# Two more attention heads mixed with split values, and panels that take their high products first

**Profile.** The page is one execution under the profiler, slowest core; times in us unless marked ns, Lnnn a source line. Parts: engine busy times, 40 slices in busy tenths (PEclk is TensorE's granted clock), DMA queues, the critical chain, the costliest instruction groups (busy, mean ns, idle before and its releaser), DMA issues.

```text
span 950.5 us, 13952 instructions
## 1 busy us (share of the span) xinstructions
PE 943.2 (99%) x5400; PEld 826.7 (87%) x5400; DVE 665.9 (70%) x857; ACT 536.3 (56%) x691; POOL 62.3 (7%) x95
## 2 busy tenths in 40 slices
PE   9999999999999999999999999999999999999997
PEld 8999988888888888898888888999888898888886
DVE  7888869876655565688666666878887586665665
ACT  7687688535444444474454445679674465444544
POOL 1200000002000000022221000100100020000000
PEclk9999999999999999999999999999999999999999
DMA  9785335553756555547666655545435555655541
GB/s 304 227 244 168 110 123 182 199 178 118 273 181 197 199 177 184 187 160 243 207 207 204 201 177 177 181 137 170 133 133 178 177 192 185 220 178 183 194 153 44
DMA packets 119471, 173.14 MB, mean 182 GB/s; under 512 B 3168, under 2 KB 91488, under 8 KB 119424
## 3 DMA queue, kind: packets, MB, share of 16 engines
q1 hardware_dynamic: 117904, 168.41, 54.9%
q0 software_dynamic: 1376, 3.81, 1.4%
q10 hardware_dynamic: 144, 0.26, 0.1%
HBM read 171.42 MB, written 1.05 MB: 181 GB/s over the span
## 4 chain that ended last, share of the span: by engine, by line
PE 99%; DVE 0%; ACT 0%; issue 0%
PE pair L726 22%; PE pair L729 11%; PE acc L695 10%; PE acc L697 10%; PE acc L696 10%; PE pair L695 6%; PE pair L697 6%; PE pair L696 6%; PE pair L713 2%; PE pair L717 2%; PE pair L714 2%; PE acc L1065 1%; PE pair L923 1%; PE acc L1214 1%; PE acc L853 1%; PE pair L871 1%
## 5 line engine op out<-in xcount | busy, mean ns | idle before, releaser
L726 PE MATMUL pair<-actp,wh 128*128 128x512 f32 x912 | 292.8, 396 | 0.0
L1806 DVE TENSOR_TENSOR wl<-raw,wh 128x2048 fp32r<-128x2048 f32 x89 | 204.8, 2303 | 62.7 <-ACT wh L1338 62.7
L1338 ACT ACTIVATE wh<-raw 128x2048 fp32r<-128x2048 f32 x88 | 168.3, 1913 | 84.1 <-PE acc L697 84.1
L729 PEld LDWEIGHTS pair<-actp,wl 128*128 128x128 f32 x912 | 171.3, 188 | 40.0
L729 PE MATMUL pair<-actp,wl 128*128 128x256 f32 x912 | 179.2, 278 | 0.0
L1802 DVE TENSOR_TENSOR wl<-raw,wh 128x2048 fp32r<-128x2048 f32 x68 | 155.6, 2291 | 31.3 <-ACT wh L1332 30.9
L1332 ACT ACTIVATE wh<-raw 128x2048 fp32r<-128x2048 f32 x69 | 132.1, 1916 | 70.9 <-PE pair L697 27.4
L726 PEld LDWEIGHTS pair<-actp,wh 128*128 128x128 f32 x912 | 141.6, 189 | 1.4
L1553 ACT ACTIVATE arena<-pair 128x512 f32<-128x512 f32 x57 | 34.1, 598 | 170.8 <-PE pair L726 170.8
L695 PE MATMUL acc<-wh,midh 128*128 128x512 f32 x310 | 120.9, 390 | 0.0
L697 PE MATMUL acc<-wh,midl 128*128 128x512 f32 x310 | 120.6, 389 | 0.0
(11 more groups left out here) (375 smaller groups left out, 1452.3 us busy)
## 6 DMA issues: line engine op xcount, KB each, us to landing
raw<-in_w_in SPq DMA_DIRECT2D x35, 1024.0 KB, 5.2
raw<-in_mlp_w SPq DMA_DIRECT2D x32, 1024.0 KB, 5.2
raw<-in_ffn_w_gate SPq DMA_DIRECT2D x22, 1024.0 KB, 5.4
raw<-in_ffn_w_up SPq DMA_DIRECT2D x22, 1024.0 KB, 5.4
raw<-in_ffn_w_down SPq DMA_DIRECT2D x22, 1024.0 KB, 5.0
raw<-in_w_out SPq DMA_DIRECT2D x8, 1024.0 KB, 4.9
raw<-in_w_up_rnn SPq DMA_DIRECT2D x4, 1024.0 KB, 5.2
raw<-in_w_in SPq DMA_DIRECT2D x5, 512.0 KB, 5.5
```

The source lines that it names most:

```text
L726: return nc.tensor.matmul(bank[:, :].rearrange("p (u t) -> p u t", u=2), h[:, k, cs], actp[:, :, k, :], **kw)
L729: return nc.tensor.matmul(bank[:, 0:T], l[:, k, cs], acth[:, k, :], **kw)
L1338: nc.scalar.activation(wh[:, slot(n), :], raw[:, slot(n), :], ACT.Copy).then_inc(hi_ready, 1)
L1806: nc.vector.tensor_tensor(wl[:, slot(n), :], raw[:, slot(n), :], wh[:, slot(n), :].bitcast(F32), ALU.subtract).then_inc(lo_ready, 1)
```

**Old kernel.**

| | before |
|---|---|
| median of 3 runs | 952.55 us |
| profiled execution, its time and span | 952.4 us, span 950.5 us |
| TensorE (PE) busy | 943.2 us, 99% |
| VectorE (DVE) busy | 665.9 us, 70% |
| ScalarE (ACT) busy | 536.3 us, 56% |
| share of TensorE in the chain that ended last | 99% |
| longest TensorE wait listed | 1.2 us, at L871 (the start) |
| VectorE busy, 645 to 660 us, and 660 to 668 us | 12.93 of 15 us, 7.78 of 8 us |
| ScalarE busy, 645 to 660 us | 14.12 of 15 us |
| granted TensorE clock | 0.999 |

**Reference program.**

```python
# block 2, between two SwiGLU layers
z = rms_norm_2(h, mix_norm) @ w_in
qa, ka, va, qb, kb, vb, ga, gb = jnp.split(z, SPLITS, axis=-1)
ya = neighbourhood_attention_2d(qa, ka, va, na_rpb)      # 8 heads of 64, softmax(q k + bias) @ v
qb, kb = rope(qb, pos), rope(kb, pos)
yb = windowed_gqa_sink(qb, kb, vb, sink)                 # 8 heads, 2 key/value groups
merged = sigmoid(ga) * (ya @ w_branch_a) + sigmoid(gb) * (yb @ w_branch_b)
h = h + merged @ w_out
```

**Patch.**

`FV` goes from 6 to 4: heads 4 and 5 get split values in f32r (`vn4` in unused columns of the weight buffers, `vn5` in a new tile; two small tiles move into the arena to make room). Their turns move one slot later. The result of head pair 4 and 5 is written turned already (`y2`), so the turn of those columns by TensorE is left out. `token_panel` now does all products with the panel's high part, then the middle slot (`between`), and then those with the low part; the panels by feature in block 2 use `high_first` in place of `feature_tile`. The waits for the low part (`split`) move to where it is read.

```diff
+        vn5 = sb("vn5", [P, TT, P], F32R)
+        vn4 = [v[:, R * PW:R * PW + P] for v in (wh_all, wl_all)]
...
-        FV = 6
+        FV = 4
...
-        turn_at = places((7, 9, 11, 13, 15, 17, 20, 22, 23, 25, 26, 27, 28, 30, 31, 32))
+        turn_at = places((7, 9, 11, 13, 16, 18, 20, 22, 23, 25, 26, 27, 28, 30, 31, 32))
         mix_at = places((9, 11, 13, 15, 17, 19, 21, 23, 25, 26, 27, 28, 29, 31, 32, 33))
...
             def token_panel(n, banks, ah, al, k0, first, last, between=None):
                 h, l = pv(n, 4, wh), pv(n, 4, wl)
+                pe.wait_ge(hi_ready, n + 1)
                 for k in range(4):
                     for tt in range(TT):
                         s = slice(tt * P, (tt + 1) * P)
-                        m = three(ps[banks[tt]][:, :], ah[:, k0 + k, s], al[:, k0 + k, s], h[:, k, :], l[:, k, :],
-                                  first and k == 0, last and k == 3)
-                    if k == 1 and between is not None:
-                        between()
+                        nc.tensor.matmul(ps[banks[tt]][:, :], ah[:, k0 + k, s], h[:, k, :], start=first and k == 0, stop=False)
+                        nc.tensor.matmul(ps[banks[tt]][:, :], al[:, k0 + k, s], h[:, k, :], start=False, stop=False)
+                if between is not None:
+                    between()
+                split(n)
+                for k in range(4):
+                    for tt in range(TT):
+                        s = slice(tt * P, (tt + 1) * P)
+                        m = nc.tensor.matmul(ps[banks[tt]][:, :], ah[:, k0 + k, s], l[:, k, :], start=False, stop=last and k == 3)
                 return m
...
             for n in range(QKV2 + 1, BR):
-                split(n)
                 free_bank2(n)
                 if n in col2:
                     for c in range(2):
-                        m = feature_tile(n, KT, c, ps[n % 2][:, c * T:(c + 1) * T], acth, actl)
+                        m = high_first(n, c, ps[n % 2][:, c * T:(c + 1) * T])
...
-                if n == GA2 + 3:
-                    pe.wait_ge(normed, NH + FV)
-                    pe.wait_ge(midl_ready, 2)
-                    for tt in range(TT):
-                        m = nc.tensor.transpose(ps[OUT_A][:, tt * P:(tt + 1) * P], atok2[:, tt, 2 * P:3 * P], ident)
-                    m.then_inc(atok_turned, 1)
...
                 if n == VA2 + 3:
                     dve.wait_ge(vnh_ready, 1)
+                    for kt in range(TT):
+                        nc.vector.tensor_tensor(vn4[kt][:, DH:P], va[:, kt, DH * 4:DH * 5], vn4[kt][:, 0:DH].bitcast(F32), ALU.subtract)
+                    nc.vector.tensor_tensor(vn5[:, :, DH:P], va[:, :, DH * 5:DH * 6], vn5[:, :, 0:DH].bitcast(F32), ALU.subtract)
```

More of the change, by code:

```diff
@@ L125, in build @@
         cw2 = sb("cw2", [P, 2, 2, DH])
-        hid = sb("hid", [P, 2, 2, 2 * NC])
         hidt = sb("hidt", [P, 2 * CH])
@@ L177, in build @@
         pcT = carve(8224, 4, P)
-        kcd = sb("kcd", [P, GR, 2 * NC])
+        hid = carve(15392, 2, 2, 2 * NC)
+        kcd = carve(15512, GR, 2 * NC)
         thr = sb("thr", [P, T])
@@ L196, in build @@
         y3 = carve(12544, T)
+        y2 = carve(14592, T)
+        vn5 = sb("vn5", [P, TT, P], F32R)
+        vn4 = [v[:, R * PW:R * PW + P] for v in (wh_all, wl_all)]
         vns = midl[:, 4:6, :].rearrange("p k t -> p (k t)").rearrange("p (k h s d) -> p k h s d", k=TT, h=2, s=2)
@@ L650, in head2 @@
                         [va[:, kt, DH * h:DH * (h + 1)] for kt in range(TT)] if h < FV else
-                        [vns[:, kt, h - FV, :, :].rearrange("p s d -> p (s d)") for kt in range(TT)])
+                        vn4 if h == 4 else [vn5[:, kt, :] for kt in range(TT)] if h == 5 else
+                        [vns[:, kt, h - 6, :, :].rearrange("p s d -> p (s d)") for kt in range(TT)])
             g = h // 4
@@ L697, in three @@
                 return nc.tensor.matmul(out_, ll, rh, start=False, stop=stop, **kw)
[L699 to L705, removed]
             def high_first(n, c, out_):
@@ L967, in _ @@
             for n in range(KCVC, UPA):
-                if n in CMPS or n >= GA:
+                if n in CMPS:
                     split(n)
@@ L1079, in _ @@
             for u in range(2):
-                split(UPA + u)
                 if u:
@@ L1086, in _ @@
             for u in range(4):
-                split(UPR + u)
                 if u == 0:
@@ L1291, in _ @@
                     turn_out(OUT_A, atok2, 0)
-                if n == GA2 + 3:
-                    pe.wait_ge(normed, NH + FV)
-                    pe.wait_ge(midl_ready, 2)
-                    for tt in range(TT):
-                        m = nc.tensor.transpose(ps[OUT_A][:, tt * P:(tt + 1) * P], atok2[:, tt, 2 * P:3 * P], ident)
-                    m.then_inc(atok_turned, 1)
             for u in range(2):
                 for br, (ah, al) in enumerate(((midh, midl), (acth, actl))):
-                    split(BR + 2 * u + br)
                     if u == 0:
@@ L1729, in _ @@
                     act.wait_ge(va_evac, 2)
-                    nc.scalar.activation(vns[:, :, :, 0, :], va[:, :, DH * FV:DH * NH].rearrange("p k (h d) -> p k h d", h=2),
+                    for kt in range(TT):
+                        nc.scalar.activation(vn4[kt][:, 0:DH], va[:, kt, DH * 4:DH * 5], ACT.Copy)
+                    nc.scalar.activation(vn5[:, :, 0:DH], va[:, :, DH * 5:DH * 6], ACT.Copy)
+                    nc.scalar.activation(vns[:, :, :, 0, :], va[:, :, DH * 6:DH * NH].rearrange("p k (h d) -> p k h d", h=2),
                                          ACT.Copy).then_inc(vnh_ready, 1)
@@ L1754, in _ @@
                     else:
-                        act.wait_ge(atok_turned, 3)
-                        nc.scalar.activation(midh[:, 2, :], ps[OUT_A][:, 0:T], ACT.Copy)
                         act.wait_ge(normed, 2 * NH)
+                        nc.scalar.activation(midh[:, 2, :], y2, ACT.Copy)
                         nc.scalar.activation(midh[:, 3, :], y3, ACT.Copy).then_inc(midh_ready, 1)
@@ L2291, in norm2 @@
                     dve.wait_ge(ylow_ready, k - FV + 1)
-                    to = y3 if k < NH else ybT[:, (k - NH) // 2, :]
+                    to = (y2, y3)[k // 2 - 2] if k < NH else ybT[:, (k - NH) // 2, :]
                     nc.vector.tensor_tensor(to[own(k % 2)], ps[4][0:DH, 0:T], ylow[0:DH, :],
@@ L2402, in _ @@
                     dve.wait_ge(vnh_ready, 1)
-                    nc.vector.tensor_tensor(vns[:, :, :, 1, :], va[:, :, DH * FV:DH * NH].rearrange("p k (h d) -> p k h d", h=2),
+                    for kt in range(TT):
+                        nc.vector.tensor_tensor(vn4[kt][:, DH:P], va[:, kt, DH * 4:DH * 5], vn4[kt][:, 0:DH].bitcast(F32), ALU.subtract)
+                    nc.vector.tensor_tensor(vn5[:, :, DH:P], va[:, :, DH * 5:DH * 6], vn5[:, :, 0:DH].bitcast(F32), ALU.subtract)
+                    nc.vector.tensor_tensor(vns[:, :, :, 1, :], va[:, :, DH * 6:DH * NH].rearrange("p k (h d) -> p k h d", h=2),
                                             vns[:, :, :, 0, :].bitcast(F32), ALU.subtract).then_inc(vn_ready, 1)
@@ L2413, in _ @@
                         dve.wait_ge(midh_ready, 3)
-                        nc.vector.tensor_tensor(midl[:, 2, :], ps[OUT_A][:, 0:T], midh[:, 2, :].bitcast(F32), ALU.subtract)
+                        nc.vector.tensor_tensor(midl[:, 2, :], y2, midh[:, 2, :].bitcast(F32), ALU.subtract)
                         nc.vector.tensor_tensor(midl[:, 3, :], y3, midh[:, 3, :].bitcast(F32), ALU.subtract).then_inc(midl_ready, 1)
```

**After the run.** Run time went up by 0.64%.

The changed kernel takes 958.43 us (median of 6 runs, 958.25 to 959.70) against 952.55 us before: ratio 1.0064, 95% interval 1.0053 to 1.0075. It is slower by 5.9 us. Four of the six runs took 958.25 to 958.53 us and two 959.61 and 959.70 us. The profiled execution took 958.25 us, its span is 956.4 us, 5.9 us longer than before.

A forecast was written before the change was run, and what follows sets the result against it. The prediction took TensorE to bound the kernel where the change acts. It summed 952.55 + 2.0 + 3.0 - 0.95 = 956.6, plus 0.2 for token panels: 956.8 us, range 954.6 to 959.2.

The forecast's parts named there:

- TensorE bounds the kernel, and high products first remove no wait: Panels: TensorE leads the chain of waits for 99% of the span, so starting with high products removes no wait.
- Two shorter mixes and two turns less save 0.95 us: Heads 4 and 5: mixes of 0.47 instead of 0.84 us save 0.74 us, two dropped turns about 0.2 us.
- Head 4 waits 2.0 us for its low half, which ends at 655.3 us: Panel QB+1: VectorE makes head 4's low half behind other work, while TensorE wants to mix at 653.3 us.
- Head 5 waits 3.0 us, until 665.4 us: Head 5's mix: TensorE arrives at 662.3 us, but swap, copy, sum, low weights and rotary precede the low half.
- The shorter stretch between middle slot and end slot costs 0.2 us: Token panels: the shorter stretch from the middle slot to the panel's end adds 0.2 us.
- The other side, 951.6 us if VectorE and ScalarE were early enough: Strongest opposing case: VectorE and ScalarE reach those operations early enough that TensorE never waits, giving 951.6 us.
- The other bound, 959.5 us if pauses spread to later heads: Slower case: longer pauses that spread to heads after 4 and 5 would give 959.5 us.

**Why the prediction was right, with one term too small.**

**The main cause of the measured outcome.** The kernel became 5.9 us slower (952.55 to 958.43 us) mainly because two low halves of probabilities, which the new form of heads 4 and 5 needs, stand in the program order behind long work: weights, rotary work and key halves on VectorE, and for head 5 ScalarE's swap as well. From head 3's mix to head 7's TensorE needed 34.61 us instead of 30.10. With the same operations in another order on VectorE and ScalarE, the low halves ahead of the rotary work (head 5's ahead of the weights too) and ScalarE's copies for them earlier, heads 4 and 5 were mixed on time (7.76 and 14.67 us after head 3, where the change had 9.90 and 19.77), and the kernel took 956.01 us. The second cause is the later middle slot of the token panels: with the panels' new order alone, and heads 4 and 5 as before, the kernel took 954.37 us. The loss is 4.5 us from head 3 to 7 and 1.3 us from head 7 to 15. With both causes undone, the other order and the token panels of before, the kernel took 953.89 us, so 4.5 of the 5.9 us go with them; for the other 1.4 us no single cause was isolated.

**TensorE bounds the kernel, and high products first remove no wait.** Right. The only wait that the profile listed for TensorE's products before was 1.2 us at the start. With the new order of products alone nothing got faster, and the heads up to head 7 kept their time to 0.05 us.

**Two shorter mixes and two turns less save 0.95 us.** Right in kind, and nearly in size. With the low halves made earlier, head 5's mix comes 14.67 us after head 3's instead of 14.95 us, though head 4's mix, which lies between them, became shorter by 0.37 us (0.84 to 0.47 us); so about 0.1 us came in elsewhere. Where head 5 was on time and the token panels were those of before, head 6's mix came 7.44 us after head 5's instead of 7.76 us. With heads 4 and 5 in the new form and the token panels of before, heads 7 to 15 take 37.54 us instead of 37.81 us, about the two turns that went away. Together that is 0.87 us.

**Head 4 waits 2.0 us for its low half, which ends at 655.3 us.** The sum took the key halves' end in VectorE's program and added the length of a low half. Right, from program order and durations alone: the trace has 1.99 us of wait and the mix at 655.30 us.

**Head 5 waits 3.0 us, until 665.4 us.** Right in its end: 665.17 us, and the chain of waits after runs through the operations that the sum named, the evacuation, ScalarE's swap (2.56 us) and copy, VectorE's sum, low weights and rotary work. The wait that the profile lists there is only 1.15 us, because TensorE came later than forecast: after the first stop its granted clock was 0.50, which is 1.2 of 2.4 GHz, from 656.7 to 660.1 us. This cost nothing. With 17 useless products that kept TensorE busy through the first stop, the clock stayed full behind it, TensorE waited 2.75 us at head 5, and the mix came at the same time after head 3's (19.78 against 19.77 us). The Trainium skill, "TensorE: Matmul & The Clock Gate", Part 1, says that the array's clock is halved by a gate when the engine has been idle and restored by activity, and that the moment of the rise varies from run to run. This trace agrees with the two levels, 0.50 and 1.00; how the rise varies between runs of one kernel, no run here shows. Between kernels the fall varies: behind the same first stop the clock fell in the changed kernel and stayed full in the one with heads 4 and 5 in the new form and the token panels of before, where it fell behind the second.

**The shorter stretch between middle slot and end slot costs 0.2 us.** This is the term that was mis-sized: the middle slot, moved later in a token panel, leaves the other engines less time before the end slot. It measured 1.6 us, by both comparisons of heads 7 to 15 that leave all else alike: 39.42 us with the new panels alone against 37.81 us before, and 39.11 us after the change against 37.54 us with heads 4 and 5 in the new form and the panels of before. This is most of the 1.6 us by which the kernel took longer than the 956.8 us forecast: at head 7's mix the sum was right (4.34 us late, where its terms give 4.3 us), between heads 7 and 15 1.3 us came in where its terms cancel, and 0.3 us behind head 15 were in no term. The reason is visible in the trace after. In QKV2+13, a late token panel, the middle slot ends at 693.47 us and the eight low products that follow take 1.8 us (8 x 0.23). In that time VectorE must mask a head, make a low half and add up another head. VectorE's timeline of the kernel after:

```profile
693.67 0.48 DVE L1883 CUSTOM_DVE_ANT_0 arena<-acc,cst,small 128x256 f32<-128x256 f32 x1 [0.77 <-PE acc L1200]
694.08 0.08 DVE L1883 DVE_READ_ACCUMULATOR2_ANT nmax<- 128x1 f32 x1
694.08 0.48 DVE L1883 CUSTOM_DVE_ANT_0 arena<-acc,cst,small 128x256 f32<-128x256 f32 x1
...
694.48 0.69 DVE L2279 TENSOR_TENSOR mrgl<-acc,mrgl 128x512 fp32r<-128x512 f32 x1
695.20 0.42 DVE L2287 TENSOR_TENSOR xs<-acc,thr 64x256 f32<-64x256 f32 x1
695.65 0.17 DVE L2270 RECIPROCAL coef<-sums 128x2 f32<-128x2 f32 x1
695.85 0.62 DVE L2273 TENSOR_SCALAR arena<-arena,coef 128x256 f32<-128x256 f32 x2
```

The sum ends at 695.62 us, the low products would be through at 695.3 us, and the mix starts at 695.67 us; then the next turn waits for the scaling and starts at 696.52 us. Before, twelve products stood behind the middle slot (2.7 us), and none of this was seen. The prediction gave its 0.2 us with no list of operations; the list that decides is the mask, the low half, the sum of the other head and the scaling.

**The other side, 951.6 us if VectorE and ScalarE were early enough.** It did not come, and the best order tried did not reach it either: the low halves made earlier, together with the token panels of before, gave 953.89 us, still 1.4 us over the kernel before. A theory that rotary work on VectorE keeps this rest fell: with the low halves earlier and 3.9 us of rotary work left out, the time was 955.95 against 956.01 us. That does not clear VectorE: in that trace ScalarE's swap, which the new order holds back, leads to 666.67 us, and from there VectorE works without a gap to head 7's late mix at 677.32 us. Neither was isolated. Whether some order of the new form beats the kernel before stays open.

**The other bound, 959.5 us if pauses spread to later heads.** They did not: with heads 4 and 5 in the new form and the token panels of before, heads 4 and 5 waited as after the change, and heads 7 to 15 lost nothing. What the later heads lost came from the panels.

**What to carry to other kernels.**

When work moves from the bounding engine to another one, look for the place where the new operation stands in that engine's program, add up what is ahead of it from the timeline, and compare its end with the time at which the bounding engine arrives; for head 4's mix that gave 655.3 us here, against a measured 655.30. Moving a slot later inside a panel gives time to what comes before it and takes it from all that must be done before the next slot, so sum up the whole list of the other engine (mask, low half, sum, scaling), not the first operation. Check a saving of tenths of a microsecond on a saturated engine against waits of that size: the start of one landmark instruction in both traces shows them where the busy share does not.

**What the runs showed of the hardware that was not expected.**

After a stop of 2.0 us TensorE's granted clock fell to 0.50 in the changed kernel, and the fall came 1.4 us after TensorE had begun again, for 3.4 us. The same stop (1.98 us) did not bring it down in the kernel with heads 4 and 5 in the new form and the token panels of before. Where it falls decides its price: hidden under a wait it cost nothing, but behind the second stop, when the first had been filled with useless products, the time from head 5's mix to head 6's grew from 7.41 to 8.78 us, and the kernel took 959.80 instead of 958.43 us. In the profiled execution of the kernel with heads 4 and 5 in the new form and the token panels of before it fell behind the second stop as well, and that execution took 959.50 us where the fastest of the five took 956.46. Two of the six runs of the changed kernel took 959.61 and 959.70 us, near the 959.80 us of the kernel with useless products; that the clock fell at the second stop in them too is likely but not shown, since only a run of 958.25 us was profiled.

TensorE's busy share hid the small waits: with the new panels alone the matmul rows list 0.2 us of idle time between 640 and 735 us, while head 15 came 1.6 us late against head 7; the weight loads list 1.4 us of waits for VectorE's sum before the same line, in three waits. The Trainium skill, "Perfetto Trace Analysis", "Identifying the Most-Contended Engine", says that matmul busy time is a bad measure because the matmuls are pipelined, and that the weight loads' busy share is one of two better ones. The traces agree as far as they go: matmul busy is 99% in both kernels, weight loads 87% before and 86% after. Neither share tells 5.9 us; the starts do.
